# Three short convolutions by token rows in place of channel columns, in a one-core hybrid-layer kernel

## The chip, the core and the metric

One core of a Trainium2 chip runs the kernel. The metric is the time on the device in microseconds (us), the median of the runs.

## What is computed

Two blocks over x of 256 tokens x 2048, all float32. The first block norms x, projects it with one wide weight, and mixes an mLSTM and a gated delta rule; the second has windowed attention, gated linear attention and a feed-forward layer. The change touches the delta rule's inputs: each of its q, k, v (16 heads of 128) passes a causal convolution of width 4 over the tokens and a silu, and q and k are normed per head:

```python
def _causal_conv_silu(x, w):
    xp = jnp.pad(x, ((0, 0), (kw - 1, 0), (0, 0)))
    y = sum(w[j] * xp[:, j:j + s] for j in range(kw))
    return jax.nn.silu(y)

def _l2norm(x):
    return x * lax.rsqrt(jnp.sum(x * x, axis=-1, keepdims=True) + NORM_EPS)
```

## The kernel before

**Products.** 780 half chunks of weights (two blocks of 128 rows x 512 columns each) run through TensorE in one long order; one half chunk is a *slot*. A weight is split into a rounded part `weight_hi` (ScalarE, L1376) and a rest `weight_lo` (VectorE, L1773), and so is the left side; each block is then multiplied three times for each of two tiles of 128 tokens, 12 matmuls a slot (L1348 to L1350). Weights come by DMA from SyncE's queue in chunks of two slots, three chunks deep; the splits run three slots ahead of the product (`AHEAD`), into a ring of four.

**Side work.** `side_table` puts every other step in a slot; in each slot each engine first does its side steps in the order of the table and then the splits. TensorE, ScalarE and VectorE walk slot by slot; GpSimd runs its steps one after the other, each when its inputs are there; ScalarE also issues the smaller DMAs. `block_table` and `settle` give each intermediate one of 15 blocks of 128x1024, and whoever claims one waits for its former users. All transpositions of TensorE have line L943.

**The delta rule.** Jobs dk0, dq0, dv0, dz0, then the same for g = 1, 2, 3, each of 8 slots and 4 heads; `END[key]` is the slot after the job's last. The steps of one key, with slots counted from there: `kept` (0) scales the product into `raw` with tokens on the partitions; `convturn` (1) turns it in 8 transpositions, so that channels lie on the partitions; `convtap` (2, 4): ScalarE copies the last tap, VectorE adds the other three by shifted columns, each times a column of `cwcol`; `convsilu` (5): ScalarE takes the tanh, VectorE makes `y`. For q and k, `dnorm` (7 to 9) turns `y` back in 8 transpositions so that ScalarE can sum squares per token, and `dsc` uses `y` with channels on the partitions. For v, `dv` turns `y` back in 8 more and VectorE scales it into a block `bv`.

**The head.** x is turned in 8 groups of 4 (`xturn`), each scaled into `x_hi` by ScalarE and `x_lo` by VectorE. ScalarE loads small inputs on the way (`small_inputs`): norm rows, then two loads of conv weights (turned in `cols` into `cwcol`), then four loads of gate biases. TensorE runs a few matmuls on zeros as a filler.

Of the kernel before, what the change touches and what calls it, by code (L numbers as in the profile page):

```python
# [12 lines left out]
P = 128  # L13
T = 256
# [171 lines left out]

EVICT = {
# [32 lines left out]
def side_table():  # L220
# [14 lines left out]
    def kept_conv(key, slot):  # L235
        put(slot, "kept", key)
        for c in (0, 2):
            put(slot + 1, "convturn", key, c)
            put(slot + 2 + c, "convtap", key, c)
        put(slot + 5, "convsilu", key)  # L240

    for key in ("dk0",):
        kept_conv(key, END[key])
# [3 lines left out]
    for g in range(4):  # L247
        for key in (f"dk{g}", f"dq{g}", f"dv{g}"):
            if key != "dk0":
                kept_conv(key, END[key])  # L250
# [18 lines left out]
        put(s + 36, "dv", g, 0), put(s + 36, "dv", g, 1)  # L269
# [90 lines left out]
def gla_at(put, hp, s, k, v, t):  # L360
# [19 lines left out]
    "conv": ("convturn", "convtap", "convsilu"),  # L380
# [18 lines left out]
    "pool": {"dinv": ("zero", "")},  # L399
}  # L400
for _engine, _names in {
        "pe": "cols0 cols xturn gate1 fsum rel1 convturn dnorm dsc dX dv du0 dbu du1 do dout chan mdec mscore "
              "mturn mnum mout ggate2 gsum gscore gkend gstate go gout alog aturn apv fturn",
        "act": "xturn sqsum kept tanh convtap convsilu dnorm du0 du1 donorm dout chan mexp mturn msq mout "
               "ggabs ggexp ggln gkend gsq gout aexp aturn apv fturn",
        "dve": "cols xturn kept silu gate0 gate2 fsum rel0 rel1 convtap convsilu dsc dT dX dv dbu do "
# [7 lines left out]
def signals(engine, name, args, part):  # L414

    if name == "apv" and engine == "act":
# [18 lines left out]
def block_table():  # L435
# [10 lines left out]
    for job in JOBS:  # L446
        key, kind = job[0], kind_of(job[0])
        if kind in KEPT:
            n = number_of(key) if key not in ("gq", "gk") else 0
            last = {"dk": ("pe:convturn", key, 2), "dq": ("pe:convturn", key, 2), "dv": ("pe:convturn", key, 2),  # L450
                    "mv": ("pe:mnum", n), "gv": ("pe:go", n), "av": ("pe:apv", n, 3)}
            live(("raw", key), ("kept", key), last.get(kind, ("pe:chan", key, 2)))
        if kind in ("dk", "dq", "dv"):
            live(("y", key), ("convtap", key, 0), ("pe:dv", n, 1) if kind == "dv" else ("pe:dsc", n, 5))
            live(("th", key), ("convsilu", key), ("dve:convsilu", key))
        if kind in ("mq", "mk", "gq", "gk", "aq", "ak"):
# [10 lines left out]
    for g in range(4):  # L467
# [10 lines left out]
        live(("bv", g), ("dv", g, 0), ("pe:du1", g))  # L478
# [43 lines left out]
def bank_table():  # L522

    t = []
    same = {"cols0": "dve", "cols": "dve", "fsum": "dve", "rel1": "dve", "dnorm": "act", "dsc": "dve",
            "dX": "dve", "dv": "dve", "du0": "act", "dbu": "dve", "du1": "act", "do": "dve", "dout": "act",
            "chan": "act", "mdec": "dve", "mturn": "act", "mout": "act", "gscore": "dve",
            "gkend": "act", "xturn": "dve", "sqsum": "act", "gout": "act"}
    for step in STEPS:
# [5 lines left out]
        elif name == "convturn":  # L535
            t.append((step, step, (("dve:convtap",) + args,), None))
# [70 lines left out]
def _build(nc, ctx, a, out):  # L607
# [16 lines left out]
    cwcol = sb("conv_columns", [P, 2 * 96])  # L624
# [5 lines left out]
    minus_half = sb("minus_half", [P, 1])  # L630
    gemm = [[ctx.enter_context(nc.psum_tensor(f"gemm_{i}_{j}", [P, NC], F32)) for j in range(NT)] for i in range(2)]
# [32 lines left out]
    def at(signal, *args):  # L664

        if signal.startswith("dma:"):
# [4 lines left out]
    DMAS = {"dma:rel0": 32, "dma:rel1": 16, "dma:gload": 96, "dma:const2": 16,  # L671
# [32 lines left out]
    def heads(ap, i):  # L704
        return by_head(part(ap, i))

# [231 lines left out]
    def tensor_program(e):  # L938
# [19 lines left out]
        def cols():  # L958
            w.wait_ge(sem("dma:norm_rows"), 16 * 7)
            p, rows = open_bank("cols"), blk("rows")  # L960
            turn(p[:, KD:NV], rows[0:NV - KD, P:2 * P])
            turn(p[:, P:P + 96], rows[0:96, 2 * P:3 * P])
            turn(p[:, P + 96:P + 192], rows[0:96, 3 * P:4 * P]).then_inc(sem("pe:cols"))
# [8 lines left out]
        def xturn(key, m):  # L972
# [6 lines left out]
            if key == "u1" and m == 0:  # L979
                e.matmul(gemm[0][0][:, :], xfer[:, 0:P], xfer[:, 0:NC], start=True, stop=True)  # L980
# [24 lines left out]
        def convturn(key, c):  # L1005
            w.wait_ge(*at("act:kept", key))
            w.wait_ge(*at("dve:kept", key))
            p = open_bank("convturn", key, c)
            turn_pair(p, blk("raw", key), c).then_inc(sem("pe:convturn"))

        def dnorm(key, i):
            w.wait_ge(*at("dve:convsilu", key))
            p, y = open_bank("dnorm", key, i), blk("y", key)
            for h in range(HB):
                m = turn(p[:, h * P:(h + 1) * P], y[:, h * T + i * P:h * T + (i + 1) * P])
            m.then_inc(sem("pe:dnorm"))
# [14 lines left out]
        def dsc(g, q):  # L1031
            yk = blk("y", f"dk{g}")
            w.wait_ge(*at("dve:convsilu", f"dq{g}"))
            p = open_bank("dsc", g, q)
            y = yk if q in (0, 1, 4) else blk("y", f"dq{g}")
# [51 lines left out]
        def dv(g, i):  # L1087
            w.wait_ge(*at("dve:convsilu", f"dv{g}"))
            p, y = open_bank("dv", g, i), blk("y", f"dv{g}")
            for h in range(HB):  # L1090
                m = turn(p[:, h * P:(h + 1) * P], y[:, h * T + i * P:h * T + (i + 1) * P])
            m.then_inc(sem("pe:dv"))

        def apply_U(g, i, p):
            U, bv = heads(blk("U", g), i), heads(blk("bv", g), i)
# [4 lines left out]
        def du0(g):  # L1100
            w.wait_ge(*at("dve:dY", g, P))
            w.wait_ge(*at("dve:dv", g, 0))
# [1377 lines left out]
```

## Time and profile before

| | |
|---|---|
| median of 3 runs | 2363.2 us (2360.24 to 2363.79) |
| the profiled execution | 2362.88 us, its span 2361.1 us |
| busy, share of the span: TensorE (matmul), VectorE, ScalarE, GpSimd | 99%, 61%, 50%, 11% |
| DMA | 430.80 MB, 182 GB/s over the span |
| mean granted clock of TensorE | 0.998 |

Times in rows are us from the span's start unless marked ns. PE is TensorE's matmuls, PEld its weight loads, DVE VectorE, ACT ScalarE, POOL GpSimd; a q behind an engine means its instruction queue. Matmuls overlap, so the start of one to the start of the next tells the pace, not their lengths.

### The profile page before, as it was taken

The numbers are of one execution on the slowest core, as the hardware profiler recorded it, in microseconds if no ns is written. First come the engines' busy times: TensorE is split into PE (matmuls) and PEld (weight loads), VectorE is DVE, ScalarE is ACT, GpSimd is POOL, SyncE is SP. The second block draws the span as 40 slices with busy tenths as digits, with TensorE's granted clock in tenths as the row PEclk, the third lists the DMA queues.
The fourth block names the chain that finished last, engine by engine and source line by source line (L and its number), as shares of the span: only waits on it lengthen the run. The fifth ranks groups of instructions, "written<-read, shape, count | busy, mean of one in ns | idle before, by whom it ended". The sixth has DMA issues, their size and how long they took to land.

```text
span 2361.1 us, 28323 instructions
## 1 busy us (share of the span) xinstructions
PE 2345.2 (99%) x11364; PEld 1928.6 (82%) x11364; DVE 1431.4 (61%) x1708; ACT 1178.9 (50%) x1687; POOL 260.7 (11%) x344
## 2 busy tenths in 40 slices
PE   8999999999999999999999999999999999999998
PEld 7887888888888888888888778788888888888887
DVE  6665665575566555665865556476555455557775
ACT  6544454544445444555645455465444444445654
POOL 0053005305300530000000010000000000000000
PEclk9999999999999999999999999999999999999999
DMA  6565457546545754765675454466655665655554
GB/s 212 197 174 165 143 179 191 183 143 174 165 144 180 189 183 155 235 199 196 213 239 163 152 179 143 143 205 211 193 193 180 195 195 180 195 192 190 191 194 142
DMA packets 241425, 430.80 MB, mean 182 GB/s; under 512 B 32276, under 2 KB 36637, under 8 KB 241294
## 3 DMA queue, kind: packets, MB, share of 16 engines
q1 hardware_dynamic: 228240, 413.45, 54.7%
q10 hardware_dynamic: 13054, 15.54, 2.2%
q8 instruction: 90, 1.47, 0.2%
q14 instruction: 41, 0.34, 0.0%
HBM read 423.66 MB, written 5.29 MB: 182 GB/s over the span
## 4 chain that ended last, share of the span: by engine, by line
PE 96%; POOL 1%; issue 1%; ACT 1%; DMA 0%; DVE 0%; SPq 0%; ACTq 0%; POOLq 0%; DVEq 0%
PE gemm L1348 29%; PE gemm L1350 29%; PE gemm L1349 29%; PE side L943 3%; POOL arena L2325 1%; PE side L1038 1%; PE side L1271 1%; PE side L1286 0%; PE side L1310 0%; PE side L1097 0%; PE side L1240 0%; PE side L1042 0%; DVE weight_lo L1773 0%; DMA arena<-delta_blocks 0%; PE side L1154 0%
## 5 line engine op out<-in xcount | busy, mean ns | idle before, releaser
L1773 DVE TENSOR_TENSOR weight_lo<-weight_raw,weight_hi 128x1024 fp32r<-128x1024 f32 x776 | 964.6, 1247 | 734.2 <-ACT weight_hi L1376 732.3
L1376 ACT ACTIVATE weight_hi<-weight_raw 128x1024 fp32r<-128x1024 f32 x780 | 820.9, 1056 | 849.1 <-PE gemm L1350 815.2
L1348 PE MATMUL gemm<-weight_hi,x_hi 128*128 128x512 f32 x2368 | 938.3, 396 | 2.8 <-DVE weight_lo L1773 2.8
L1350 PE MATMUL gemm<-weight_hi,x_lo 128*128 128x512 f32 x2368 | 923.6, 390 | 0.0
L1349 PE MATMUL gemm<-weight_lo,x_hi 128*128 128x512 f32 x2368 | 922.6, 390 | 0.0
L1348 PEld LDWEIGHTS gemm<-weight_hi,x_hi 128*128 128x128 f32 x2368 | 445.0, 188 | 100.4 <-issue 8.6
L1350 PEld LDWEIGHTS gemm<-weight_hi,x_lo 128*128 128x128 f32 x2368 | 444.7, 188 | 94.2
L1349 PEld LDWEIGHTS gemm<-weight_lo,x_hi 128*128 128x128 f32 x2368 | 445.3, 188 | 88.9 <-issue 0.5
L1348 PE MATMUL gemm<-weight_hi,lhs_hi 128*128 128x512 f32 x736 | 287.1, 390 | 0.0
L1350 PE MATMUL gemm<-weight_hi,lhs_lo 128*128 128x512 f32 x736 | 286.4, 389 | 0.0
L1349 PE MATMUL gemm<-weight_lo,lhs_hi 128*128 128x512 f32 x736 | 286.3, 389 | 0.0
L2325 POOL TENSOR_TENSOR stats<-stats,minus_half 128x4 f32<-128x4 f32 (+4 forms) x20 | 28.1, 1406 | 1850.0 <-DVE stats L1776 1850.0
L1350 PEld LDWEIGHTS gemm<-weight_hi,lhs_lo 128*128 128x128 f32 x736 | 138.1, 188 | 28.9
L1349 PEld LDWEIGHTS gemm<-weight_lo,lhs_hi 128*128 128x128 f32 x736 | 138.2, 188 | 28.6
L1348 PEld LDWEIGHTS gemm<-weight_hi,lhs_hi 128*128 128x128 f32 x736 | 138.2, 188 | 28.1
L2325 POOL TENSOR_TENSOR arena<-arena 128x28 f32<-128x28 f32 (+26 forms) x256 | 137.2, 536 | 63.7 <-DMA arena<-delta_blocks 44.0
L1773 DVE TENSOR_TENSOR lhs_lo<-arena,lhs_hi 128x512 fp32r<-128x512 f32 x184 | 125.8, 683 | 0.5 <-ACT lhs_hi L1376 0.5
L1376 ACT ACTIVATE lhs_hi<-arena 128x512 fp32r<-128x512 f32 x184 | 113.2, 615 | 1.1 <-PE gemm L1350 1.1
L1376 ACT ACTIVATE arena<-side 128x512 f32<-128x512 f32 (+1 forms) x77 | 41.2, 575 | 117.6 <-PE side L943 76.9
L943 PEld LDWEIGHTS side<-constants,arena 128*128 128x128 f32 (+3 forms) x646 | 74.7, 141 | 17.5 <-issue 5.0
L943 PE MATMUL side<-constants,arena 128*128 128x128 f32 (+3 forms) x646 | 85.9, 274 | 2.6 <-DVE x_lo L1779 1.2
L1447 ACT ACTIVATE arena<-gemm,stats 128x512 f32<-128x512 f32 x66 | 41.8, 685 | 46.3 <-PE gemm L1350 46.3
(197 smaller groups left out, 1016.6 us busy)
## 6 DMA issues: line engine op xcount, KB each, us to landing
weight_raw<-in_w_in_dram SPq DMA_DIRECT2D x206, 1024.0 KB, 5.1
weight_raw<-in_w_out_dram SPq DMA_DIRECT2D x48, 1024.0 KB, 5.1
weight_raw<-in_w_gate_dram SPq DMA_DIRECT2D x44, 1024.0 KB, 5.2
weight_raw<-in_w_up_dram SPq DMA_DIRECT2D x44, 1024.0 KB, 5.2
weight_raw<-in_w_down_dram SPq DMA_DIRECT2D x44, 1024.0 KB, 5.0
arena<-rel_line ACTq DMA_DIRECT2D x8, 384.0 KB, 5.7
weight_raw<-in_w_in_dram SPq DMA_DIRECT2D x4, 512.0 KB, 7.1
arena<-delta_blocks ACTq DMA_DIRECT2D x16, 128.0 KB, 5.3
```

Source lines behind the costliest of these rows:

```text
L943: return e.transpose(o, i, IDN[0:n, 0:n])
L1038: m = e.matmul(p[:, (h % 2) * T:(h % 2 + 1) * T], yk[:, h * T:h * T + P], y[:, h * T:(h + 1) * T], start=True, stop=True)
L1271: m = e.matmul(o, *both[x][z], start=z == 0, stop=z == len(both[x]) - 1)
L1348: e.matmul(pair[i][:, :], xh[:, s], wh, start=first, stop=False)
L1349: e.matmul(pair[i][:, :], xh[:, s], wl, start=False, stop=False)
L1350: m = e.matmul(pair[i][:, :], xl[:, s], wh, start=False, stop=last)
L1376: return e.activation(o, i, ACT.Copy, scale=scale)
L1447: s = e.activation(part(b, i), pair_of(key)[i][:, :], ACT.Tanh, scale=hr[:, i:i + 1])
L1773: return e.tensor_tensor(o, x, y, op)
L2325: return e.tensor_tensor(o, x, y, op)
```

## The change

**Conv by tokens.** The weights' taps are now loaded as rows, spread over all partitions (`taprows`, two loads of 512 KB, two slots ahead of the job's end). `raw` stays unturned. `shift` copies it by DMA one token further (two DMAs from ScalarE's queue; the first row is cleared by GpSimd). VectorE multiplies `raw` by tap 3 into `y`; GpSimd makes `raw` times tap 1. With the shifted block, GpSimd makes its product with tap 0 and adds it to the former; VectorE makes the product with tap 2 and adds it to `y`. GpSimd's sum is shifted by two tokens by DMA (`shift2`), and VectorE adds it. The silu is as before.

**q and k are turned once**, behind the silu (`yturn`, two groups of 4 transpositions, copied by ScalarE into `yc`). The squares for the norm are summed from `y` as it lies. **v isn't turned**: VectorE scales `y` in place.

**The head.** ScalarE does a one-column copy behind its first two loads, so that its table is loaded there; the filler becomes two matmuls, with a half one after the second `xturn`; the conv weights' loads and two transpositions in `cols` go; the gate biases load one slot earlier.

```diff
-    def kept_conv(key, slot):
+    def token_conv(key, slot):
+        put(slot - 2, "taprows", key)
         put(slot, "kept", key)
-        for c in (0, 2):
-            put(slot + 1, "convturn", key, c)
-            put(slot + 2 + c, "convtap", key, c)
-        put(slot + 5, "convsilu", key)
+        put(slot + 1, "shift", key)
+        put(slot + 2, "tap", key, 0)
+        put(slot + 4, "tap", key, 1)
+        put(slot + 5, "shift2", key)
+        put(slot + 7, "tap", key, 2)
+        put(slot + 8, "convsilu", key)
...
-            s0 = END[key] + (9 if key == "dk0" else 7 if key == f"dk{g}" else 8)
-            put(s0, "dnorm", key, 0), put(s0, "dnorm", key, 1)
+            put(END[key] + 9, "dnorm", key, 0), put(END[key] + 9, "dnorm", key, 1)
+            put(END[key] + 9, "yturn", key, 0), put(END[key] + 10, "yturn", key, 2)
...
-        put(s + 36, "dv", g, 0), put(s + 36, "dv", g, 1)
+        put(s + 36, "dv", g)
...
             if key == "u1" and m == 0:
-                e.matmul(gemm[0][0][:, :], xfer[:, 0:P], xfer[:, 0:NC], start=True, stop=True)
+                for i in range(2):
+                    e.matmul(gemm[0][i][:, :], xfer[:, 0:P], xfer[:, 0:NC], start=True, stop=True)
+            if key == "u1" and m == 1:
+                e.matmul(gemm[0][0][:, 0:T], xfer[:, 0:P], xfer[:, 0:T], start=True, stop=True)
...
+        def yturn(key, c):
             w.wait_ge(*at("dve:convsilu", key))
+            p = open_bank("yturn", key, c)
+            turn_pair(p, blk("y", key), c).then_inc(sem("pe:yturn"))
...
+            w.wait_ge(sem("dve:zeros"), 1)
+            copy(table_ready[:, :], xfer[:, 0:1])
...
+        def shift(key):
+            v = by_tile(blk("raw", key))
+            w.wait_ge(*at("act:kept", key))
+            w.wait_ge(*at("dve:kept", key))
+            A = by_tile(claim("one back", key))
+            load(A[1:P], v[0:P - 1], f"dma:shift_{CONV_KEYS.index(key) % 2}")
+            load(A[0:1, 1], v[P - 1:P, 0], f"dma:shift_{CONV_KEYS.index(key) % 2}")
+
+        def shift2(key):
+            v, W = by_tile(blk("later", key)), by_tile(blk("two back", key))
+            w.wait_ge(*at("pool:tap", key, 1))
+            load(W[2:P], v[0:P - 2], f"dma:shift2_{CONV_KEYS.index(key) % 2}")
+            load(W[0:2, 1], v[P - 2:P, 0], f"dma:shift2_{CONV_KEYS.index(key) % 2}")
...
+        def tap(key, z):
+            y = claim("y", key) if z == 0 else blk("y", key)
+            if z == 0:
+                w.wait_ge(*at("dma:taprows", key))
...
+                tt(by_tile(y), by_tile(blk("raw", key)), over(tap_row(key, 0), 1, NT), ALU.mult).then_inc(sem("dve:tap"))
+            elif z == 1:
+                A = blk("one back", key)
+                w.wait_ge(*at("dma:shift", key))
+                w.wait_ge(*at("pool:tap:far", key, 1))
+                after(tt(by_tile(A), by_tile(A), over(tap_row(key, 1), 1, NT), ALU.mult))
+                tt(y, y, A, ALU.add).then_inc(sem("dve:tap"))
+            else:
+                w.wait_ge(*at("dve:tap", key, 1))
+                w.wait_ge(*at("dma:shift2", key))
+                w.wait_ge(*at("pool:tap", key, 1))
+                tt(y, y, blk("two back", key), ALU.add).then_inc(sem("dve:tap"))
...
+            if z == 0:
+                V = by_tile(claim("later", key))
...
+                scaled[key] = w.mark(tt(V, raw_, over(tap_row(key, 2), 1, NT), ALU.mult))
+            if z == 1:
+                V, W = blk("later", key), claim("two back", key)
...
+                tt(by_tile(W), A, over(tap_row(key, 3), 1, NT), ALU.mult).then_inc(sem("pool:tap"))
...
+                after(tt(V, V, W, ALU.add))
+                e.memset(W[0:2, 0:NC], 0.0).then_inc(sem("pool:tap"))
```

## Rows read from the trace of the kernel before

**Rows 1.** Page, part 1 (busy us, share, instructions), and who TensorE waited for
```profile
PE 2345.2 (99%) x11364; PEld 1928.6 (82%) x11364; DVE 1431.4 (61%) x1708; ACT 1178.9 (50%) x1687; POOL 260.7 (11%) x344
...
PE gemm L1348 <- DVE weight_lo L1773: 2.8, 2, 1.8
PE side L953 <- DVE gate_work L1791: 1.4, 1, 1.4
```

**Rows 2.** Timeline of TensorE (start, length, instruction): first matmuls of slots
```profile
296.47 0.39 PE L1348 MATMUL gemm<-weight_hi,x_hi 128*128 128x512 f32 x1
...
299.99 0.48 PE L1348 MATMUL gemm<-weight_hi,x_hi 128*128 128x512 f32 x1
...
302.81 0.39 PE L1348 MATMUL gemm<-weight_hi,x_hi 128*128 128x512 f32 x1
...
446.31 0.48 PE L1348 MATMUL gemm<-weight_hi,x_hi 128*128 128x512 f32 x1
...
452.77 0.39 PE L1348 MATMUL gemm<-weight_hi,x_hi 128*128 128x512 f32 x1
...
455.49 0.39 PE L1348 MATMUL gemm<-weight_hi,x_hi 128*128 128x512 f32 x1
```

**Rows 3.** Timeline of TensorE in the head, a slot with four transpositions
```profile
18.46 0.48 PE L1348 MATMUL gemm<-weight_hi,x_hi 128*128 128x512 f32 x1
...
21.66 0.48 PE L1348 MATMUL gemm<-weight_hi,x_hi 128*128 128x512 f32 x1
```

**Rows 4.** Timeline of the head, and its busy times by stretch with TensorE's clock
```profile
5.81 1.02 PE L980 MATMUL gemm<-gate_work 128*128 128x512 f32 x2
6.06 1.28 ACT L1376 ACT_TABLE_LOAD   x1 [6.06 <-PE side L943]
7.36 0.84 ACT L1376 ACTIVATE x_hi<-side,norm_columns 128x256 fp32r<-128x256 f32 x2
...
10.45 0.50 PE L1348 MATMUL gemm<-weight_hi,x_hi 128*128 128x512 f32 x1 [1.78 <-DVE weight_lo L1773]
...
21.94 0.84 ACT L1376 ACTIVATE x_hi<-side,norm_columns 128x256 fp32r<-128x256 f32 x2 [1.41 <-PE side L943]
...
23.43 0.80 ACTq L1384 DMA_DIRECT2D arena<-in_dn_conv_w_dram  x2
...
29.50 1.06 ACT L1376 ACTIVATE weight_hi<-weight_raw 128x1024 fp32r<-128x1024 f32 x1 [2.07 <-issue]
...
core 0: us, PE busy (x) PEld busy (x) DVE busy (x) ACT busy (x) POOL busy (x), PEclk, DMA share, GB/s
12.00:13.00 1.00, 1.00 (x3) 0.74 (x3) 0.75 (x2) 0.53 (x1) 0.00 (x0) 0.50 1.06 384
```

**Rows 5.** Busy times by stretch, columns as above: the convolutions of g = 1
```profile
279.13:302.81 23.68, 23.68 (x116) 19.76 (x114) 14.11 (x20) 14.85 (x35) 0.00 (x0) 1.00 0.52 169
302.81:326.29 23.48, 23.48 (x113) 19.59 (x112) 17.91 (x24) 12.20 (x16) 0.00 (x0) 1.00 0.54 176
326.29:349.07 22.78, 22.78 (x107) 18.93 (x106) 15.50 (x22) 13.08 (x30) 0.00 (x0) 1.00 0.52 171
```

**Rows 6.** VectorE's six products of half a convolution (timeline), and its splits (groups)
```profile
308.03 2.42 DVE L1779 SCALAR_TENSOR_TENSOR arena<-side,conv_columns,arena 128x255 f32<-128x255 f32 x6
...
L1773 DVE TENSOR_TENSOR weight_lo<-weight_raw,weight_hi 128x1024 fp32r<-128x1024 f32 x776 | 964.6, 1247 | 734.2 <-ACT weight_hi L1376 732.3
```

**Rows 7.** Timeline of VectorE and GpSimd, side by side, at two places
```profile
264.83 4.06 DVE L1773 TENSOR_TENSOR weight_lo<-weight_raw,weight_hi 128x1024 fp32r<-128x1024 f32 x2
264.99 2.82 POOL L2325 TENSOR_TENSOR arena<-arena,stats 128x1024 f32<-128x1024 f32 x1 [0.28 <-DVE stats L1773]
...
1377.77 1.90 POOL L2325 TENSOR_TENSOR arena<-arena,stats 128x1024 f32<-128x1024 f32 x1 [38.87 <-DVE stats L2219]
1378.26 1.42 DVE L1773 TENSOR_TENSOR arena<-side,arena 128x256 f32<-128x256 f32 x4 [0.57 <-PE side L1286]
```

**Rows 8.** Page, part 6: DMA issues, count, KB each, median us to landing
```profile
arena<-in_final_norm_w_dram ACTq DMA_DIRECT2D x4, 512.0 KB, 8.4
x<-arena ACTq DMA_DIRECT2D x4, 512.0 KB, 4.3
```

More of the change, by code:

```diff
@@ L184 @@
     END[JOBS[_j][0]] = _i + 1
+CONV_KEYS = [f"{kind}{g}" for g in range(4) for kind in ("dk", "dq", "dv")]
 EVICT = {
@@ L379 @@
     "scalars": ("gate0", "gate1", "gate2", "fsum", "rel0", "rel1"),
-    "conv": ("convturn", "convtap", "convsilu"),
+    "conv": ("taprows", "shift", "shift2", "tap", "convsilu", "yturn"),
     "delta": ("dnorm", "dss", "drhs", "ddecay", "dmask", "dsc", "dinv", "dT", "dX", "dY", "dv", "du0",
@@ L414, in signals @@
 def signals(engine, name, args, part):
+    if name == "tap" and engine == "pool":
+        return args[1] == 1
     if name == "apv" and engine == "act":
@@ L449, in block_table @@
             n = number_of(key) if key not in ("gq", "gk") else 0
[L450 to L454, printed above, removed]
+            last = {"mv": ("pe:mnum", n), "gv": ("pe:go", n), "av": ("pe:apv", n, 3)}
+            if kind in ("dk", "dq", "dv"):
+                live(("raw", key), ("kept", key), ("dve:tap", key, 0), ("dma:shift", key), ("pool:tap", key, 1))
+                live(("one back", key), ("shift", key), ("dve:tap", key, 1), ("pool:tap", key, 1))
+                live(("later", key), ("tap", key, 0), ("dma:shift2", key))
+                live(("two back", key), ("tap", key, 1), ("dve:tap", key, 2))
+                for z in range(2):
+                    live(("taps", key, z), ("taprows", key), ("dve:tap", key, 1), ("pool:tap", key, 1))
+            else:
+                live(("raw", key), ("kept", key), last.get(kind, ("pe:chan", key, 2)))
+        if kind == "dv":
+            live(("y", key), ("tap", key, 0), ("pe:du1", n))
             live(("th", key), ("convsilu", key), ("dve:convsilu", key))
+        if kind in ("dk", "dq"):
+            live(("y", key), ("tap", key, 0), ("pe:yturn", key, 2), ("act:dnorm", key, 1))
+            live(("th", key), ("convsilu", key), ("act:dnorm", key, 1))
+            live(("yc", key), ("yturn", key, 0), ("pe:dsc", n, 5))
         if kind in ("mq", "mk", "gq", "gk", "aq", "ak"):
@@ L664, in at @@
     def at(signal, *args):
+        if signal in ("dma:taprows", "dma:shift", "dma:shift2"):
+            n = CONV_KEYS.index(args[0])
+            return sem(f"{signal}_{n % 2}"), DMAS[signal] * (n // 2 + 1)
         if signal.startswith("dma:"):
@@ L705, in heads, with tap_row @@
         return by_head(part(ap, i))
+    def tap_row(key, j):
+        r = CONV - 1 - j
+        return part(blk("taps", key, r // 2), r % 2)
     def by_tile(ap):
@@ L1085, in dY @@
             m.then_inc(sem("pe:dY"))
[L1087 to L1092, printed above, removed]
         def apply_U(g, i, p):
-            U, bv = heads(blk("U", g), i), heads(blk("bv", g), i)
+            U, bv = heads(blk("U", g), i), heads(blk("y", f"dv{g}"), i)
             for h in range(HB):
```

136 lines of the change are left out of this document (58 added, 78 removed).

## The prediction

> **What bounds the kernel now.** I read part 1 of the page first, then who TensorE waited for, and only then single slots. Part 1 has the matmul row of TensorE at 99% of the span, VectorE at 61%, ScalarE at 50%. A matmul's busy time overlaps its neighbour's, so a high share alone proves little. The waits prove more: VectorE's `weight_lo` held TensorE back twice in the whole run, 2.8 us together [rows 1], and the other five rows of that view are one wait each, the longest 1.4 us. So nearly every microsecond of TensorE's stream is on the path that sets the end, and what is taken out of that stream shortens the kernel, as long as no new wait fills the hole.
>
> The price of a transposition must be read from the pitch of the products, since busy time hides it. A product's first matmul starts 2.72 us after the one before when nothing stands between (452.77 to 455.49) [rows 2]. With one group of 8 transpositions ahead of the next product (`dnorm`), two slots take 296.47 to 302.81, 6.34 us, 0.90 over two plain ones. With `convturn` ahead, 446.31 to 452.77, the excess is 6.46 - 5.44 = 1.02 us. A group of 4 makes one slot 3.20 us (18.46 to 21.66) [rows 3], so 0.48. That is 0.11 to 0.13 us for each 128x128 transposition.
>
> **TensorE's part of the change.** For each of the four groups of heads, g:
> - `convturn` goes for dk, dq, dv: 3 groups of 8, 3 x 1.02 = 3.06 us.
> - `dnorm`'s transpositions go for dk, dq (the norms are now summed from `y` as it lies): 2 x 0.90 = 1.80 us.
> - `dv`'s transpositions go (v is used as it lies): 0.90 us.
> - `yturn` comes: 2 groups of 4 for dk and for dq, 4 x 0.48 = 1.92 us.
>
> That is 3.84 us for each g, **15.4 us** in all. No other engine covers these today, since they stand in TensorE's own queue. Bounds: 14 us, if a transposition is worth only 0.11 (128 of them fewer), and 15.4, if the break of stride counts too. I take 15.4, which is measured on the very groups. The two shorter transpositions of conv weights in `cols`, and the copy to `cwcol`, are worth 0.2 us at most; I leave them out.
>
> **The head.** ScalarE's table load runs from 6.06 to 7.34, and the first `x_hi` follows at 7.36 [rows 4]; the first product waits for that, through `weight_hi` and `weight_lo`, until 10.45. Moved to the start, where ScalarE waits for inputs anyway, the load costs nothing: gain 1.28 us. The Trainium skill, "ScalarE: Activation LUTs", section "What ACT_TABLE_LOAD costs", gives a drain of 1.38 us besides the load of 1.28; no drain shows in that row, and by the page the gain would be 2.7 us. Next, TensorE's clock was granted at 0.50 in each whole microsecond from 12 to 15 (one of three rows alike stands in [rows 4]), that is at 1.2 GHz in place of 2.4, after TensorE had had little to do between its filler (5.81 to 6.83) and 10.45. The change doubles that filler (1.02 us as it stands), puts a half one behind the second turn of x, and the first product comes sooner, so the hole closes; if the clock holds, 3 x 0.5 = 1.5 us come back. From 21.94 on ScalarE leads: it had waited 1.41 us for TensorE there, so what TensorE gains ahead of that point carries on. ScalarE then loses two loads of conv weights (0.80 us of issue at 23.43, but beside the sums of squares, so 0.2 us counts). The four loads of gate biases move one slot earlier, with the weight split that queues behind them; they made ScalarE idle 2.07 us ahead of the split at 29.50, and cost the same in the earlier slot. Sum 1.28 + 1.5 + 0.2 = **3.0 us**; bounds 0 (if landing weights hold the head) and 3.6.
>
> **The convolutions.** Each conv used to be 4 ScalarE copies and 12 VectorE products out of PSUM, six in 2.42 us, so 4.84 us on VectorE [rows 6]. Now VectorE has four operations of 128x1024 with both inputs in SBUF, at `weight_lo`'s mean of 1.24 us: 5.0 us, no change. `dv` on VectorE becomes one operation in place of two, even as well. ScalarE gives up four copies and gets six DMA issues at about 0.4 us, and two copies of turned blocks for dk and dq; it is busy 12 to 15 us of some 23 in a conv stretch [rows 5], so I cost it at nothing (the squares of `dnorm` stay as many, read from SBUF in place of PSUM); its cover is that it splits weights three slots (8.2 us) ahead. What queues behind its new wait, `shift2` for GpSimd, is that split. GpSimd, idle in these stretches today, gets three operations of 128x1024 per conv at 1.90 us [rows 7], 5.7 us, and two small clears. DMA gets 2 MB per conv on top of a share of 0.52 to 0.54 at about 170 GB/s; scaled, some 0.8: no bound.
>
> Here the trace has a warning. Two `weight_lo` that ran beside GpSimd's 128x1024 product took 4.06 us together, and GpSimd's took 2.82 in place of 1.90, whereas VectorE's additions out of PSUM at 1378.26 ran through another such product at full speed [rows 7]. The two engines take turns when both have two inputs in SBUF. The Trainium skill, "SBUF — State Buffer", section "Who interferes with whom", says so: a VectorE instruction with two SBUF inputs and a GpSimd one that reads SBUF exclude each other for a whole instruction. By that rule the trace agrees, and the old products out of PSUM were free of it while all of the new ones aren't. So GpSimd's 5.7 us must fit beside VectorE's work. The three conv stretches of g = 1 have VectorE busy 14.11, 17.91 and 15.50 us [rows 5]; with 5.7 on each, 19.8, 23.6, 21.2. The stretches become about 22.7, 22.5 and 21.9 long. Only the middle one is over, by 1.1 us, and splits three slots ahead absorb that. So bounds: 0, and 4 x 1.1 = 4.4 us given back. VectorE must also pause for the tanh and for GpSimd in order, so I take **2 us**, near the middle.
>
> **The sum.** The profiled execution took 2362.88 us (span 2361.1), 0.3 under the median of the runs, 2363.2. 2362.9 - 15.4 - 3.0 + 2 = 2346.5; the forecast is **2346 us**, 0.7% faster, its own range 2341 to 2353.
>
> **Rivals.**
> (a) VectorE becomes the bound in the conv stretches. If GpSimd's operations cost 2.82 us each, as where they collided [rows 7], a conv adds 8.5 us, and the three stretches come to 22.6, 26.4 and 24.0 against 67.1 together: 5.9 us over for each g, 24 in all, less what the weights split ahead absorb (taken as 2 us per g): 16 us given back, 2360 us. It is the page's rule on shared inputs at its full price. For it: every new VectorE operation shares. Against: a collision's length holds the other engine's work too, so it is counted twice.
> (b) The chain of two shifts comes too late for `yturn`, **slower**. From the end of a product to its `yturn` there are 9 slots and two groups of 4, 9 x 2.72 + 0.96 = 25.4 us. The chain holds five operations of at most 1.24 us (the preceding key's silu, evacuation, last tap, tanh, silu), 6.2; two GpSimd operations at 1.90, 3.8; two pairs of issues at 0.80, 1.6; up to two turns lost to VectorE, 0 to 2.5; and two landings. At 4.3 us, the row of 512 KB out of the arena [rows 8], it takes 20.2 to 22.7 and is hidden by at least 2.7. At 8.4 us, the row of the broadcast 512 KB loads, it takes 28.4 to 30.9: late by about 4.3 for each of 8 keys, 34 us, 2378 us. It eats the whole gain of 18.4, 2.3 us a key, from landings of about 7.4 us. Against it: a shift moves rows of 2 KB inside the arena, nearer to the 4.3 row.
> (c) The gain is not there: TensorE, with fewer transpositions, meets waits on `weight_lo` that they used to cover, and only the head is kept: 2360 us. Against it: in plain runs of slots without any transposition TensorE keeps 2.72 already, so VectorE and ScalarE follow at that pace.
>
> **How the numbers follow.** Forecast 70%, (a) 12%, (b) 10%, (c) 8%. Range 2340 to 2360: the forecast's own, the lower bound of the head and transpositions below, and up to (a) and (c) above; (b) is left out. A measurement of this kernel can tell about 0.2%, 4.7 us, from no change. Faster by more than that, below 2358.5: the forecast's 70%, half of (a), a third of (c) and a little of (b), 0.81. Same: most of the rest of (a) and (c), 0.09. Slower: the most of (b) and the tail of (a), 0.10.
>
> **What will show it.** Slots that had `convturn`, `dv` or the second half of `dnorm` fall to 2.72; 4-groups of `yturn` stand in 3.20 us slots, and no wait of TensorE on `convsilu` shows. The table load stands before 4 us, the first product at about 9.2, and no stretch of the head has a clock of 0.50. If (a) holds, TensorE's waits on `weight_lo` grow in the dq and dv stretches; if (b), it waits ahead of the transpositions, with shift landings over 7 us. I would be wrong if TensorE's waits outside the head sum to over 6 us.

## The result, and the profile after

The changed kernel takes 2625.5 us (four runs, 2623.9 to 2626.5) against 2363.1 for the kernel before (2360.2 to 2363.8): 1.1112 times as long, 95% interval 1.1099 to 1.1126. Forecast were 2346 us and a range of 2340 to 2360; the sign was wrong. The profiled execution has a span of 2624.4 us, 263.3 more than before.

The page of the changed kernel, part 1, its row of TensorE's clock, and who TensorE waited for; they answer to [rows 1].

```profile
PE 2390.1 (91%) x11238; PEld 1951.7 (74%) x11238; DVE 1454.2 (55%) x1607; ACT 1167.9 (45%) x1656; POOL 357.6 (14%) x404
...
PEclk8879988897899978999999999999999999999999
...
PE gemm L1356 <- DVE weight_lo L1794: 170.0, 20, 14.0
PE side L965 <- DVE arena L1871: 16.9, 1, 16.9
PE side L1016 <- DVE gate_parts L1794: 9.8, 1, 9.8
PE side L1105 <- DVE arena L1794: 8.7, 1, 8.7
PE side L1072 <- DVE arena L1984: 8.4, 1, 8.4
PE side L1105 <- DVE arena L1800: 8.0, 1, 8.0
```

TensorE, at 99% before, waits 221.8 us in these 25 waits, two for each of the 12 convolutions and one more. VectorE itself is busy for less of the span than before: it comes late, it isn't full. The clock's row dips only in the first 40% of the span, where the convolutions stand. Busy times by stretch, for the convolutions of g = 1 in the changed kernel; they answer to [rows 5], 69.9 us for the three where there are 136.1 now:

```profile
350.44:394.63 44.19, 26.21 (x100) 20.63 (x98) 16.47 (x13) 11.29 (x15) 8.06 (x5) 0.81 0.32 102
394.63:441.08 46.45, 28.19 (x105) 22.17 (x104) 18.48 (x15) 12.94 (x28) 8.04 (x5) 0.79 0.43 138
441.08:486.57 45.49, 27.86 (x105) 21.96 (x104) 18.02 (x15) 12.83 (x28) 7.59 (x4) 0.76 0.46 150
```

VectorE has little more work than its 14.1, 17.9 and 15.5 us before, in stretches twice as long. How one wait goes on costing shows TensorE's timeline in the changed kernel, first at the start of the convolution dk1, then behind one of its waits.

```profile
350.44 0.47 PE L1356 MATMUL gemm<-weight_hi,x_hi 128*128 128x512 f32 x1
...
353.29 0.39 PE L1356 MATMUL gemm<-weight_hi,x_hi 128*128 128x512 f32 x1
...
356.01 0.39 PE L1356 MATMUL gemm<-weight_hi,x_hi 128*128 128x512 f32 x1
...
389.69 0.80 PE L1356 MATMUL gemm<-weight_hi,x_hi 128*128 128x512 f32 x1 [13.79 <-DVE weight_lo L1794]
391.14 0.63 PE L1356 MATMUL gemm<-weight_hi,x_hi 128*128 128x512 f32 x1
392.42 0.63 PE L1356 MATMUL gemm<-weight_hi,x_hi 128*128 128x512 f32 x1
...
394.63 0.40 PE L1356 MATMUL gemm<-weight_hi,x_hi 128*128 128x512 f32 x1
...
397.75 0.48 PE L1356 MATMUL gemm<-weight_hi,x_hi 128*128 128x512 f32 x1
...
400.96 0.48 PE L1356 MATMUL gemm<-weight_hi,x_hi 128*128 128x512 f32 x1
```

A plain slot is still 2.72 us (353.29 to 356.01), and a slot with four turned blocks of `yturn` 3.21 (397.75 to 400.96), the predicted 3.20. After the 13.79 us of waiting the first product runs at a granted clock of 0.50 (390 to 394 in the busy times by stretch, 1.2 GHz) and takes 4.94 us (389.69 to 394.63), 2.2 over a plain one. 25 times that is 55 us, an estimate from this one wait; 221.8 + 55 makes 277, and less the gain of TensorE and the head, some 16 by the runs below, it comes to the 263 lost, within 3.

Where VectorE's lateness comes from shows the timeline of ScalarE, GpSimd and VectorE through the convolution dq0.

```profile
98.97 12.24 ACTq L1392 DMA_DIRECT2D arena<-arena  x2
...
99.06 3.42 POOL L2348 TENSOR_TENSOR arena<-arena 128x1024 f32<-128x1024 f32 x1 [21.51 <-DVE arena L1797]
...
111.31 3.90 ACT L1384 ACTIVATE weight_hi<-weight_raw 128x1024 fp32r<-128x1024 f32 x4 [12.33 <-issue]
...
114.67 2.35 DVE L1794 TENSOR_TENSOR weight_lo<-weight_raw,weight_hi 128x1024 fp32r<-128x1024 f32 x2
...
129.02 4.75 POOL L2348 TENSOR_TENSOR arena<-arena 128x1024 f32<-128x1024 f32 x2 [26.54 <-DMA arena<-arena]
...
131.46 4.66 DVE L1794 TENSOR_TENSOR arena<-arena 128x1024 f32<-128x1024 f32 x2 [14.43 <-POOL arena L2348]
...
134.38 1.50 ACTq L1392 DMA_DIRECT2D arena<-arena  x2
...
135.99 1.06 ACT L1384 ACTIVATE weight_hi<-weight_raw 128x1024 fp32r<-128x1024 f32 x1 [20.78 <-issue]
...
136.03 3.67 DVE L1794 TENSOR_TENSOR weight_lo<-weight_raw,weight_hi 128x1024 fp32r<-128x1024 f32 x3
```

The shift is issued at 98.97, and GpSimd's second product, which waits for it, starts at 129.02: 30 us where the forecast's chain had 4.3, and its rival 8.4. Two queues stand still meanwhile. ScalarE is held 12 us at the issue of the single row behind the long transfer, and later does no work for 20.8 us, until the second shift is issued; `weight_hi` is behind both. VectorE waits 14.4 us at the second tap, and `weight_lo` is behind it. TensorE lost 7.0 and 13.3 us to these two.

DMA issues of the changed kernel, the convolutions' own; they answer to [rows 8]. The two shifts have hardly another size, and no landing is given for them.

```profile
arena<-in_dn_conv_w_dram ACTq DMA_DIRECT2D x24, 512.0 KB, 8.1
arena<-arena ACTq DMA_DIRECT2D x12, 508.0 KB
arena<-arena ACTq DMA_DIRECT2D x12, 504.0 KB
```

The packet records of the trace have it. The two shifts of dq0, both in packets of 4 KB (times in us):

```
issued   partitions   first packet begins   last packet ends   packets in flight at most
 98.97      127            +1.3                 +29.3                   2
134.38      126            +1.5                  +3.5                  17
```

All 12 convolutions show this: 26.4 to 34.4 us for the transfers of 127 partitions, 3.5 to 3.7 for those of 126.

### The profile page after: what moved, and what is told of

Read it like the earlier page. It is cut to its first block, busy times and chain, and to the rows that moved or that the text cites. A ratio compares the mean times of both kernels' runs of the same rounds, so it can differ in the third digit from the quotient of the medians.

```text
span 2624.4 us, 28168 instructions
## 1 busy us (share of the span) xinstructions
PE 2390.1 (91%) x11238; PEld 1951.7 (74%) x11238; DVE 1454.2 (55%) x1607; ACT 1167.9 (45%) x1656; POOL 357.6 (14%) x404
## 4 chain that ended last, share of the span: by engine, by line
PE 78%; issue 10%; DMA 4%; POOL 2%; DVE 2%; ACT 0%; ACTq 0%; POOLq 0%; DVEq 0%
PE gemm L1356 24%; PE gemm L1358 24%; PE gemm L1357 24%; DMA arena<-arena 2%; POOL arena L2348 2%; PE side L965 2%; DMA arena<-in_dn_conv_w_dram 1%; DVE arena L1794 1%; PE side L1053 1%; PE side L1279 0%; DVE weight_lo L1794 0%; ACTq L1392 0%; PE side L1294 0%; PE side L1318 0%; PE side L1105 0%
## 5 line engine op out<-in xcount | busy, mean ns | idle before, releaser
L1356 PE MATMUL gemm<-weight_hi,x_hi 128*128 128x512 f32 x2368 | 961.9, 406 | 170.3 <-DVE weight_lo L1794 170.0
L1357 PE MATMUL gemm<-weight_lo,x_hi 128*128 128x512 f32 x2368 | 941.0, 397 | 0.0
L1358 PE MATMUL gemm<-weight_hi,x_lo 128*128 128x512 f32 x2368 | 940.3, 397 | 0.0
L1356 PEld LDWEIGHTS gemm<-weight_hi,x_hi 128*128 128x128 f32 x2368 | 457.4, 193 | 280.8 <-DVE weight_lo L1794 179.3
L1358 PEld LDWEIGHTS gemm<-weight_hi,x_lo 128*128 128x128 f32 x2368 | 455.9, 193 | 99.2
L1357 PEld LDWEIGHTS gemm<-weight_lo,x_hi 128*128 128x128 f32 x2368 | 457.7, 193 | 92.3 <-issue 0.5
L2348 POOL TENSOR_TENSOR arena<-arena 128x1024 f32<-128x1024 f32 (+26 forms) x292 | 223.4, 765 | 496.2 <-DMA arena<-arena 230.9
L1794 DVE TENSOR_TENSOR arena<-arena 128x1024 f32<-128x1024 f32 (+2 forms) x69 | 101.5, 1481 | 126.7 <-POOL arena L2348 126.2
L965 PE MATMUL side<-constants,arena 128*128 128x128 f32 (+1 forms) x516 | 69.8, 274 | 19.1 <-DVE arena L1871 16.9
L965 PEld LDWEIGHTS side<-constants,arena 128*128 128x128 f32 (+1 forms) x516 | 60.1, 140 | 33.2 <-DVE arena L1871 17.3
```

Of the source, the lines that this page charges most:

```text
L965: return e.transpose(o, i, IDN[0:n, 0:n])
L1356: e.matmul(pair[i][:, :], xh[:, s], wh, start=first, stop=False)
L1357: e.matmul(pair[i][:, :], xh[:, s], wl, start=False, stop=False)
L1358: m = e.matmul(pair[i][:, :], xl[:, s], wh, start=False, stop=last)
L1794: return e.tensor_tensor(o, x, y, op)
L2348: return e.tensor_tensor(o, x, y, op)
```

## The experiments

**Is it the transfer's shape?** `e1_two_pieces` issues the same bytes as 112 and 15 partitions:

```diff
-            load(A[1:P], v[0:P - 1], f"dma:shift_{CONV_KEYS.index(key) % 2}")
+            load(A[1:113], v[0:112], f"dma:shift_{CONV_KEYS.index(key) % 2}")
+            load(A[113:P], v[112:P - 1], f"dma:shift_{CONV_KEYS.index(key) % 2}")
```

> The changed kernel with its shift of 127 partitions issued as two transfers, 112 partitions and 15; nothing else differs, not the bytes, the queue, the waits or the engines. Theory (one engine): the 127-partition transfer goes through a single DMA engine, one 4 KB packet after another, and lands 26 to 34 us after its issue, while the one of 126 partitions lands in 3.5. In two pieces it lands in about 4 us, the 24 stalls of TensorE go, and the terms of the prediction are left: 2344 us (2338 to 2352). Rival A (the engines' sharing of SBUF, or transfers inside SBUF colliding with the weights' loads): bytes and engines are the same, so it stays above 2500 us. Rival B (VectorE becomes the bound once the stalls are gone): 2355 to 2365 us, with waits on weight_lo in every convolution.

Measured: 2386.6 us, 1.0107 times the kernel before (1.0091 to 1.0122). One line takes back 239 us of the loss, so the shape is the main cause and rival A falls. But 2344 is missed by 43 us. Rival B's sign shows, 18 waits of TensorE on `weight_lo`, 19.2 us together, at a higher price than it gave; the rest is taken up below.

`e2_row_first` exchanges the two lines of `shift`, so that ScalarE's queue isn't held by the row behind the long transfer:

```diff
+            load(A[0:1, 1], v[P - 1:P, 0], f"dma:shift_{CONV_KEYS.index(key) % 2}")
             load(A[1:P], v[0:P - 1], f"dma:shift_{CONV_KEYS.index(key) % 2}")
-            load(A[0:1, 1], v[P - 1:P, 0], f"dma:shift_{CONV_KEYS.index(key) % 2}")
```

> The changed kernel with the order of the shift's two loads reversed: the single row first, the 127 partitions second. ScalarE's queue then is no longer held for 11 to 17 us by the issue of the row behind the long transfer, but the landing of the long one stays as late. Theory (the landing sets the time): VectorE's second tap still waits some 30 us behind the shift, with the weight splits behind it, so one longer stall of 16 to 20 us takes the place of two that sum to about 22 us for each convolution: 2540 to 2610 us. Rival (the blocked issue on ScalarE's queue is what costs): the first stall of each convolution, about 9.7 us, goes without anything in its place: 2510 us or less.

Measured: 2631.0 us (1.1142, 1.1127 to 1.1158), not faster than the change. Ten waits of up to 22.1 us for `weight_lo`, 198.1 us in sum, take the place of 20 that summed to 170.0. The rival falls: the landing sets the time, not the queue. The expected gain of 15 to 85 us didn't come either.

**What does such a transfer cost if nobody waits for it?** `e4_spare_shift` adds it to the kernel before, into a block that nobody reads; `f3_spare_pieces` does the same in two pieces. First `e4`, then `f3`:

```diff
+        put(slot + 1, "spare", key)
...
+            A = by_tile(claim("spare", key))
+            load(A[1:P], v[0:P - 1], f"dma:spare_{CONV_KEYS.index(key)}")
...
+            load(A[1:113], v[0:112], f"dma:spare_{CONV_KEYS.index(key)}")
+            load(A[113:P], v[112:P - 1], f"dma:spare_{CONV_KEYS.index(key)}")
```

> The kernel before, with one more transfer for each of the 12 convolutions on ScalarE's queue: 127 partitions of raw, shifted by one, into a block that nobody reads. It should again land in some 27 us through one DMA engine. Theory: what costs is that somebody waits for it; here nobody does, and no transfer is issued behind it, so the time stays within 0.3% of 2363 us. Rival (the crowded DMA engine delays the weights' loads that share it, 1 MB every 5.4 us): weights land late, TensorE waits, 2390 us or more.

> The kernel before with the spare transfer that nobody reads, in two pieces of 112 and 15 partitions. In one piece of 127 it cost 106 us. Theory (the one crowded DMA engine holds up the weights' loads, which spread over all engines and are complete only with the slowest): the same 508 KB in two pieces costs less than 8 us, 2363 to 2371 us. Rival (the bytes and ScalarE's queue are the price): above 2430 us.

Measured: in one piece 2468.0 us (1.0455, 1.0440 to 1.0469), in two 2362.2 (1.0005, 0.9996 to 1.0015). Here the rival of `e4` was right and my theory wrong: a transfer without a reader costs 106 us, 9 for each convolution. Who ScalarE waited for, in the kernel before and in `e4`:

```profile
ACT weight_hi L1376 <- DMA weight_raw<-in_w_in_dram: 21.8, 6, 5.6
```

```profile
ACT weight_hi L1387 <- DMA weight_raw<-in_w_in_dram: 149.6, 43, 6.7
```

The weights' loads land late while the long transfer runs, and with them the splits and the products. The packet records of the changed kernel show how. A load of weights has 512 packets of 2 KB. Of the one issued at 355.05, while the long shift of dk1 runs, some 480 start within 4.7 us, and the last 31 follow one by one, about 0.24 us apart, up to 11.9 us after the issue; in the kernel before, the last packet of the load issued at 299.07 starts 4.5 us after it. A sixteenth of 512 is 32, so I read the tail as one engine's share, without which the load isn't complete. The bytes are innocent: in two pieces they cost nothing that can be told from none.

`f4_counts` gives each convolution's spare transfer another number of partitions:

```diff
+            r = (127, 126, 125, 124, 122, 121, 120, 119, 117, 116, 113, 112)[CONV_KEYS.index(key)]
+            load(A[1:r + 1], v[0:r], f"dma:spare_{CONV_KEYS.index(key)}")
```

> The kernel before with the spare transfer, each convolution with another number of partitions, in order 127, 126, 125, 124, 122, 121, 120, 119, 117, 116, 113, 112, rows of 4 KB. Theory: the engines used are the largest divisor of the count up to 16, so 1, 14, 5, 4, 2, 11, 15, 7, 13, 4, 1, 16; from issue to the last packet some 27 us by one engine, 14 by two, 7 by four, 6 by five, and 3 to 5 above. Rival (only the odd counts, or only the primes, are slow; the rest spread evenly): 124, 122 and 116 land in under 5 us. The time should lie between those of the kernel before and 2468 us, near 2385 us.

Measured: 2378.0 us (one run). From issue to the end of the last packet, by the packet records (us):

```
partitions         127   113   122   124   116   125   119   121   117   126   120   112
divisor up to 16     1     1     2     4     4     5     7    11    13    14    15    16
landing           33.6  28.1  17.1  11.2   9.6   7.7   7.4   4.8   3.5   3.8   4.0   3.0
```

The landing follows the largest divisor up to 16, down to some 4 us, and neither the bytes nor odd and even: 122 and 124 are slow. The Trainium skill, "DMA: Bandwidth & Descriptors", section "Why a DMA increments its semaphore by 16 and not by 1", has it so: the slowest dimension of the transfer is dealt out to the largest number of DMA engines, up to 16, that divides it, and 127 partitions go to one. By that rule this table agrees at all 12 counts, though from 13 up the landings, 3.0 to 4.0 us, no longer tell the numbers apart. Only 127 and 113 cost TensorE time here, 13.9 and 4.3 us in the stretches of their groups of heads.

**What holds the two-piece version 25 us behind the kernel before?** Three edits of it, of g = 1 to 3 only, so 9 of 12 convolutions: `f1` cuts the tap rows' transfers, `f2` GpSimd's work (n is 8 there), `k1` only GpSimd's reading. Of the last two the sum alone is shown; both products are changed alike.

```diff
 f1_fewer_taps
+            r = 16 if number_of(key) else P
...
-                load(claim("taps", key, z).rearrange("p (j n) -> p j n", j=2),
+                load(claim("taps", key, z).rearrange("p (j n) -> p j n", j=2)[0:r],
 f2_small_gpsimd
-                after(tt(V, V, W, ALU.add))
+                after(tt(V[:, 0:2 * n], V[:, 0:2 * n], W[:, 0:2 * n], ALU.add))
 k1_writes_only
-                after(tt(V, V, W, ALU.add))
+                after(e.memset(V, 0.0))
+                after(e.memset(V, 0.0))
```

> The two-piece version, whose loads of tap rows for g = 1 to 3 write 16 partitions in place of 128 (9 MB less is moved; issues and waits stay; the values of the other partitions are left over, so the output of those convolutions is left out of account). The two-piece version stands at 2386.6 us; against the kernel before it loses some 17 us in the convolutions of g = 0, 8 in g = 1, 12 in g = 2 and 8 in g = 3 (transpositions' gain taken off). Theory D (the added transfers, tap rows above all, make weights and taps land late): the 28 us of g = 1 to 3 shrink to under 10, 2360 to 2370 us. Theory G (GpSimd's three operations, by the shared SBUF access and by their length ahead of the second shift): 2380 us or more.

> The two-piece version, whose three GpSimd operations of g = 1 to 3 work on 8 columns of each tile, the sum on 16, in place of whole rows (most of two taps is left out there; transfers, issues and waits stay). Theory G: GpSimd no longer holds VectorE's operations up nor delays the second shift, for which ScalarE's queue waits with the weight splits behind it: the 28 us of g = 1 to 3 shrink to under 8, 2358 to 2368 us. Theory D (late landings): 2380 us or more.

> The two-piece version, whose three GpSimd operations of g = 1 to 3 are each replaced by two memsets of the same destination (0.96 us each in the trace of the changed kernel, so 1.9 us as one product alone; the two taps that they carried are left out there). GpSimd is as long at work ahead of the second shift as before, but reads nothing. Theory L (the sharing of SBUF reads with VectorE): the 28 us of loss in g = 1 to 3 go as with the 8-column operations: 2364 to 2370 us. Theory Q (the time of GpSimd's chain ahead of the second shift, for which ScalarE's queue waits): 2378 us or more.

Measured: `f1` 2387.8 us, no change from 2386.6, so theory D falls for the tap rows; `f2` and `k1` keep every transfer, so it falls for the rest too. `f2` 2366.2 (1.0018, 1.0009 to 1.0028) and `k1` 2368.0 (1.0025, 1.0014 to 1.0036): GpSimd at work for as long as its products take alone, but only writing, comes within 2 us of GpSimd with next to nothing to do. So it is the sharing of reads, 18.6 us in 9 convolutions (2386.6 less 2368.0), 2.1 each. Sharing lengthens both sides, VectorE's operations and GpSimd's own chain ahead of the second shift; which of the two carries the price these runs don't divide, but `h1` below, which gives the second shift a slot more, gains only 3 us. The same stretch (the convolution dq1) on GpSimd and VectorE, first in `e1_two_pieces`, then in `k1_writes_only`:

```profile
320.77 5.99 POOL L2349 TENSOR_TENSOR arena<-arena 128x1024 f32<-128x1024 f32 x2 [3.69 <-DMA arena<-arena]
...
321.14 3.43 DVE L1795 TENSOR_TENSOR arena<-arena 128x1024 f32<-128x1024 f32 x1
324.49 4.49 DVE L1795 TENSOR_TENSOR weight_lo<-weight_raw,weight_hi 128x1024 fp32r<-128x1024 f32 x2
```

```profile
322.57 0.96 POOL L2390 MEMSET arena<- 128x1024 f32 x1 [4.27 <-DMA arena<-arena]
323.58 0.95 POOL L2391 MEMSET arena<- 128x1024 f32 x1
...
321.56 1.22 DVE L1795 TENSOR_TENSOR arena<-arena 128x1024 f32<-128x1024 f32 x1
322.70 2.35 DVE L1795 TENSOR_TENSOR weight_lo<-weight_raw,weight_hi 128x1024 fp32r<-128x1024 f32 x2
```

The same three VectorE operations, one of the convolution and two splits, take 7.92 us beside GpSimd's product and sum, and 3.57 where GpSimd only writes. The Trainium skill, "SBUF — State Buffer", section "Who interferes with whom", limits the exclusion to GpSimd instructions that read SBUF; by that the traces agree.

**Can the same work be placed better?** Nine versions keep the whole computation. `h1` moves the second shift and what follows one slot later. `h2` moves GpSimd's three operations to VectorE, `h3` adds a slot to that. `h6` spreads VectorE's operations over more slots, `h4` issues both shifts from GpSimd's idle queue, `h5` does both, `h7` to `h9` put the tail of `h5` 1, 3 and 4 slots later.

```diff
 h1_shift2_later
-        put(slot + 5, "shift2", key)
+        put(slot + 6, "shift2", key)
 h2_on_vectore
+                after(tt(by_tile(W), by_tile(A), over(tap_row(key, 3), 1, NT), ALU.mult))
+                m = w.mark(tt(by_tile(A), by_tile(A), over(tap_row(key, 1), 1, NT), ALU.mult))
+                after(tt(V, V, W, ALU.add))
 h6_spread
+        put(slot + 3, "tap", key, 3)
         put(slot + 4, "tap", key, 1)
+        put(slot + 6, "tap", key, 4)
 h8_two_slots_more
-        put(slot + 8, "tap", key, 2)
+        put(slot + 10, "tap", key, 2)
```

> The two-piece version with the second shift, the last tap and what follows one slot (2.7 us) later. Theory Q: ScalarE comes to the second shift 2.7 us later and waits so much less for GpSimd; most of the 45 us of loss in the 12 convolutions goes: 2360 to 2370 us. Theory L: GpSimd and VectorE take turns as before, 2380 us or more.

> The two-piece version with GpSimd's three operations and two small clears moved to VectorE, 3 x 1.24 us and two clears more for each convolution, the whole computation kept. VectorE's three stretches of g = 1 come to about 18, 22 and 19 us of 22.7. Theory: without GpSimd's reads, and with the second shift's data ready sooner, the loss goes in all 12 convolutions: 2345 us (2340 to 2355), which beats the kernel before. Rival (VectorE's longer run at the second tap uses up the splits ahead): 2358 us or more, with TensorE waiting for weight_lo once in each convolution.

> As the version with all on VectorE, and the second shift, the last tap and what follows one slot later. If what is left there is ScalarE's wait at the second shift, this is faster than it by 2 us or more; if VectorE's sum of work, the same within 2 us.

> The version with all on VectorE (2387 us), its five operations of the second tap spread over more slots: one product a slot earlier, the second-tap product and sum two slots later, behind the issue of the second shift. Work, transfers and queues are the same. Theory R (the run of five operations in a row, 5.7 us, with weight splits behind it, and ScalarE's wait for its end): the second shift can go 1.2 us sooner, weight_lo comes between, 2365 to 2378 us. Rival S (the sum of VectorE's work, or weights that land late): the same within 4 us.

> The version with all on VectorE, both shifts issued from GpSimd's queue in place of ScalarE's; GpSimd has nothing else to do in these stretches. Theory Q (ScalarE waits up to 6 us at the second shift with weight splits, and through them the next weights' loads, behind it; 9 such waits sum to 54 us): that wait goes, 2358 to 2372 us. Rival R or S (VectorE): 2382 us or more. How long GpSimd takes to issue a transfer, and whether that disturbs VectorE, no trace here shows yet.

> Both edits: shifts issued from GpSimd's queue, VectorE's operations spread. If Q and R each carry a part, this is faster than either alone, 2350 to 2362 us, and what the transpositions and the head bring (about 18 us) begins to show; if S, 2380 us or more.

> As the version before it, with the second shift, the last tap and what follows one slot later, so that VectorE waits less for the second landing. If that wait is what is left: 2 to 8 us faster than it; if not, the same within 2 us.

> The version with shifts from GpSimd's queue, VectorE's operations spread and the tail one slot later (2375 us), its last tap and what follows two more slots (5.4 us) later. There VectorE still waited up to 3.9 us for the landing of the second shift, 10 us behind its issue, with weight splits behind it. Theory (every step of the chain stood too early in the engines' written order, and waits in order hold the splits): these waits go too, 2350 to 2360 us, faster than the kernel before. Rival (VectorE's sum of work): 2370 us or more.

> As the version before it, one more slot later. If two slots cleared the waits, the same within 2 us; if not all, 2 to 5 us faster.

Measured, in us, with the ratio to the kernel before and its interval:

```
h1_shift2_later          2383.3   1.0090 (1.0073 to 1.0106)
h2_on_vectore            2387.2   1.0101 (1.0086 to 1.0116)
h3_on_vectore_later      2381.7   1.0082 (1.0067 to 1.0097)
h6_spread                2392.7   1.0128 (1.0113 to 1.0143)
h4_shifts_from_gpsimd    2397.6   1.0147 (1.0131 to 1.0164)
h5_gpsimd_spread         2387.8   1.0110 (1.0095 to 1.0125)
h7_gpsimd_spread_later   2375.4   1.0057 (1.0042 to 1.0072)
h8_two_slots_more        2375.1   1.0055 (1.0043 to 1.0068)
h9_three_slots_more      2369.0   1.0037 (1.0023 to 1.0050)
```

Most of my expectations here missed on the slow side. `h1` speaks against theory Q once more. `h2` shows that taking GpSimd away isn't enough: the three operations now lengthen VectorE's own queue. By its number `h8` went to its rival, VectorE's sum of work; but `h9`, with the same work one slot later, is 6 us faster, so the sum alone isn't it. And each edit that removes a wait lets the next one show. Rows of who waited for whom, in turn: ScalarE in `h2`, at the second shift; ScalarE in `h4`, at the tanh of `convsilu`; TensorE in `h8`, ahead of `yturn`.

```profile
ACT weight_hi L1384 <- DVE arena L1795: 54.2, 9, 6.7
```

```profile
ACT arena L1485 <- DVE arena L1780: 44.0, 11, 7.1
```

```profile
PE side L965 <- DVE arena L1786: 12.9, 6, 3.5
PE gemm L1356 <- DVE weight_lo L1780: 7.3, 5, 1.8
```

The last is the wait of the prediction's rival (b), at the place that it named, but only once all others are gone. A later tail helped `h5` by 12 us (`h7`); two more slots gave nothing, a further one 6 us. What remains there, 7 us against the kernel before where the forecast had 18 of gain before the give-back, the runs don't divide between the chain's length, VectorE's sum of work and a third cause that no edit isolates: the second shift lands 3.5 to 3.7 us after its issue in `h2`, from ScalarE's queue, but 3.4 to 10.8 in `h9`, from GpSimd's, seven of 12 over 4.5.

**The head alone.** `e3_head_alone` takes only the early table load and the longer fillers (the half one, not shown here, too) to the kernel before:

```diff
+            w.wait_ge(sem("dve:zeros"), 1)
+            copy(table_ready[:, :], xfer[:, 0:1])
...
+                for i in range(2):
+                    e.matmul(gemm[0][i][:, :], xfer[:, 0:P], xfer[:, 0:NC], start=True, stop=True)
```

> The kernel before with only the head's edits: the early table load and the longer filler products; the conv weights' loads and transpositions stay. The prediction's head term: 1.28 us for the table load, 1.5 us for the clock, so 2360.4 us against 2363.1 (faster by 2.8; 1.3 if the clock doesn't hold). Rival: landings of weights hold the head and nothing comes back, 2363 us.

Measured: 2359.1 us against 2361.6 in the same comparison, 0.9990 (0.9981 to 0.9999). Of all versions only this one is faster than both kernels, by 2.5 us, under the 0.2% that the prediction gave as what can be told for sure.

## Why the prediction was wrong, step by step

- **What bounds the kernel now** held: TensorE's waits and the slots at the lower clock behind them account for the loss within 3 us. Rival (c), waits in the shortened slots, didn't show: plain slots keep 2.72 us.
- **TensorE's part**, 15.4 us, was near, its size somewhat off. In the stretches of `k1` without a wait, slot against slot with the kernel before, those that lost 8 transpositions are 0.77 to 0.85 us shorter, not 0.90 to 1.02, and those with `yturn` about 0.36 longer. The differences of one g sum to 3.44 us against 3.84, 13.8 us in all: just under my lower bound of 14. The first slot of dk1 shows one: 2.85 us (350.44 to 353.29), 3.62 before (279.13 to 282.75).
- **The head**, 3.0 us, measured 2.5 by `e3`. All its signs came, as the timeline and the busy times by stretch of the changed kernel show against [rows 4]: the load at 1.65 (forecast "before 4 us"), the first product at 9.17 ("about 9.2"), the clock at 1.00 where it stood at 0.50. But in `e3`, with the same table load and fillers, the first product starts at 9.75, so its place varies by more than half a microsecond; the 2.5 us stand for the sum, and its two terms aren't shown apart.

```profile
1.65 1.28 ACT L1384 ACT_TABLE_LOAD   x1 [1.65 <-PEq L2514]
...
9.17 0.50 PE L1356 MATMUL gemm<-weight_hi,x_hi 128*128 128x512 f32 x1
...
12.00:13.00 1.00, 1.00 (x8) 0.88 (x7) 0.49 (x1) 0.81 (x2) 0.00 (x0) 1.00 1.07 387
```

- **The landing** is the step that failed. Rival (b) bounded it by 4.3 and 8.4 us [rows 8], both rows of 512 KB and both of transfers over 128 partitions. I matched them by size and by where the bytes lie, "nearer to the 4.3 row"; what counts is how the outermost dimension divides, and 508 KB through one engine take 26 to 34 us. The rival had the right sign, a price of 34 us where it was 239 (`e1`), and the wrong place: it priced the lateness for `yturn`, nine slots on, while the waits that came first stood in the written order of ScalarE and VectorE, with the weight splits behind them. The prediction named the split behind `shift2` and then costed ScalarE "at nothing", because splits run three slots, 8.2 us, ahead. That cover is real and too short for 30 us.
- **DMA as no bound** was wrong in the same way: `e4` lost 106 us by one full engine, which a share over 16 doesn't show. Busy times of the changed kernel while the long transfer of dq0 runs, its share of DMA 0.27:

```profile
98.97:128.31 29.34, 18.03 (x70) 14.07 (x69) 5.85 (x5) 3.90 (x5) 3.42 (x1) 0.88 0.27 90
```

- **GpSimd's share of VectorE**, 2 us, was mis-sized, and so was rival (a) at 16. `k1` has 2.1 us for each of 9 convolutions; for all 12 that would be 25, an estimate from it, if g = 0 were like them. It isn't quite: dk0 shares with the gates' small operations, which I didn't look at. VectorE in `e1_two_pieces` and in the kernel before, the same two operations of 32 columns:

```profile
48.74 2.48 DVE L1795 TENSOR_TENSOR gate_work<-gate_work,gate_bias 128x32 f32<-128x32 f32 x2
...
51.26 2.36 DVE L1801 SCALAR_TENSOR_TENSOR gate_work<-gate_work 128x32 f32<-128x32 f32 x1
```

```profile
47.82 0.30 DVE L1773 TENSOR_TENSOR gate_work<-gate_work,gate_bias 128x32 f32<-128x32 f32 x2
...
48.15 0.19 DVE L1779 SCALAR_TENSOR_TENSOR gate_work<-gate_work 128x32 f32<-128x32 f32 x1
```

  A short operation waits for a whole long one of GpSimd (two from 48.67 to 53.56 in `e1`), and ScalarE's gates, with weight splits behind them, wait with it. Summing busy times, as the prediction did (19.8, 23.6, 21.2 us of 22.7), can't show that: the price is the delay of what stands behind, not the sum.
- **What would show it**: waits of TensorE outside the head over 6 us were to mean that I was wrong; they sum to over 220.

Open stays what the change would give with the shift in two pieces, no shared reads in all 12 convolutions, and yet no further work on VectorE. No run has that and the whole computation; `k1`, with 9 of 12 so and two taps left out there, stands 5.4 us behind the kernel before. But the starts of the same products in the profiled executions show where. Over the products that start at 43.3 to 249.4 us in the kernel before, where g = 0 stands and GpSimd reads as ever, `k1` loses 15.5 us; over those of g = 1 to 3 it gains 5.5 and `f2` 7.0, of the 10.3 that TensorE's part is worth there, while `e1` loses 15.9. `h9`, with the whole computation, loses 7.4 in g = 0 and 1.4 in the rest. So what keeps the best versions behind stands mainly in g = 0; why it loses so much there no run shows.

## What to carry to other kernels

Price a transfer by the number in its outermost dimension first: in `f4` counts with a divisor from 11 to 16 landed within 5 us, like the short rows of the profile, and a shift by one partition, 127, doesn't; cut it in two. Ask of each new wait how long it can be at worst against the lead of what is queued behind it on that engine, and of each GpSimd operation that reads SBUF which VectorE operations, the short ones too, fall beside it. A share over 16 DMA engines hides one that is full.

## What was not expected of the hardware

A transfer that nobody reads cost 106 us, because, as the packets are read above, it crowded one DMA engine, and a load of weights is complete only with that engine's sixteenth. Behind a long transfer on one engine the issue of a 2 KB one held ScalarE's queue for 11 to 17 us, in each of the 12 convolutions. And with two memsets of 0.96 us each in place of a product of GpSimd, the three VectorE operations shown took 3.57 us in place of 7.92, though GpSimd writes no less.
